# The last expert's down projection in four column units, and the last layer norm in two VectorE operations per 512 columns

## What was changed

The down weights of the last expert are loaded as four units of 1024 hidden rows by 512 columns. Each gives complete columns: TensorE multiplies a unit into one bank (two halves of 256 columns on the two partition halves), ScalarE and VectorE copy a half each, TensorE scatters these columns for both row tiles while it goes on with the next unit, and VectorE adds them and takes their statistics. Within a partition, a row of a unit is now 2 KB of consecutive DRAM where it was 16 KB. The scatter of the sample rows comes last instead of first. The hidden columns of this expert keep their natural order. The last layer norm is (x - mean) * gain and then x * inverse deviation + bias, both on VectorE, per 512 columns; ScalarE takes only the square roots, one for both row tiles and one for the sample rows. The stores go out per 512 columns. The last pair leaves the loops of SyncE and ScalarE. If further pairs run, the statistics are taken again after them.

```diff
@@ -126,6 +126,10 @@
         def ring_slot(s):
             return low[:, s, :] if s < 4 else high[:, s - 4, :]
 
+        def by_block(slot):
+
+            return slot.rearrange("p (k n) -> p k n", k=8)
+
         def slot_of(m):
 
             return (m + 3) % 8
...
@@ -399,11 +403,16 @@
                             s = slot_of(m)
                             sp.wait_ge(w_used, i * UNITS + (W_FREE + m - 7))
                             rows = (FF if part == 2 else D) // 4
-                            src = wt[experts[a], q * rows:(q + 1) * rows, :].rearrange("(p k) n -> p (k n)", p=P)
-                            sp.dma_start(ring_slot(s), src).then_inc(landed[s], 16)
-
-            with sp.Fori(0, NPAIR) as i:
+                            if last and m >= UNITS - 4:
+                                src = wt[experts[a], :, 512 * q:512 * q + 512].rearrange("(k p) n -> p k n", p=P)
+                                sp.dma_start(by_block(ring_slot(s)), src).then_inc(landed[s], 16)
+                            else:
+                                src = wt[experts[a], q * rows:(q + 1) * rows, :].rearrange("(p k) n -> p (k n)", p=P)
+                                sp.dma_start(ring_slot(s), src).then_inc(landed[s], 16)
+
+            with sp.Fori(0, NPAIR - 1) as i:
                 expert_pair(i, (i * 2, i * 2 + 1))
+            expert_pair(NPAIR - 1, (E - 2, E - 1), last=True)
             sp.wait_ge(plan_ready, 1)
             pairs = sp.value_load(plan[0:1, 0:1], min_val=0, max_val=NOVP)
             with sp.If(pairs > 0):
@@ -417,15 +426,15 @@
             for a, par in enumerate((ln2g, ln2b)):
                 for nn in range(4):
                     sp.dma_start(ln2q[32 * nn:32 * nn + 32, a, :], par[512 * nn:512 * nn + 512].partition_broadcast(32)).then_inc(ln2q_in, 16)
-            sp.wait_ge(y_ready, 1)
-            sp.dma_start(y[0:P, :], acc[:, 0, :]).then_inc(y_out, 16)
-            sp.wait_ge(ys_ready, 1)
-            for nn in range(4):
-                sp.dma_start(y[2 * P:2 * P + NS, 512 * nn:512 * nn + 512], acc_s[32 * nn:32 * nn + NS, :]).then_inc(y_out, 16)
-            for n, cols in ((2, slice(0, D // 2)), (3, slice(D // 2, D))):
-                sp.wait_ge(y_ready, n)
-                sp.dma_start(y[P:2 * P, cols], acc[:, 1, cols]).then_inc(y_out, 16)
-            sp.wait_ge(y_out, 16 * 7)
+            for tt in range(2):
+                for c in range(4):
+                    sp.wait_ge(y_ready, 4 * tt + c + 1)
+                    sp.dma_start(y[P * tt:P * tt + P, 512 * c:512 * c + 512], acc[:, tt, 512 * c:512 * c + 512]).then_inc(y_out, 16)
+                if tt == 0:
+                    sp.wait_ge(ys_ready, 1)
+                    for nn in range(4):
+                        sp.dma_start(y[2 * P:2 * P + NS, 512 * nn:512 * nn + 512], acc_s[32 * nn:32 * nn + NS, :]).then_inc(y_out, 16)
+            sp.wait_ge(y_out, 16 * 12)
 
 
         @block.gpsimd
@@ -890,6 +899,46 @@
                                            wt[:, kk, 512 * nn:512 * nn + 512], start=(k == 0), stop=(k == 7))
                     mm.then_inc(w_used, 1)
 
+            def down_last(i):
+
+                pe.wait_ge(hid_ready, i * 2 + 2)
+                for j in range(4):
+                    mm = pe.transpose(psum[6][:, P * j:P * (j + 1)], hid[:, P * j:P * (j + 1)], ident[:, :])
+                mm.then_inc(hid_tr, 1)
+                pe.wait_ge(hid_ev, i * 2 + 2)
+                pe.wait_ge(ob_act, i * 2 + 2)
+                pe.wait_ge(ob_dve, i * 2 + 2)
+                pe.wait_ge(pick_ev, i + 1)
+                for c in range(4):
+                    if c >= 2:
+                        pe.wait_ge(lob_act, c - 1)
+                        pe.wait_ge(lob_dve, c - 1)
+                    wt = by_block(unit(i, 20 + c))
+                    for k in range(8):
+                        for half in range(2):
+                            mm = pe.matmul(psum[4 + c % 2][64 * half:64 * half + 64, 0:256], hidt[:, k % 4, k // 4, :],
+                                           wt[:, k, 256 * half:256 * half + 256], start=(k == 0), stop=(k == 7))
+                    mm.then_inc(w_used, 1)
+                    if c:
+                        scatter_last(i, c - 1)
+                scatter_last(i, 3)
+                for nn in range(4):
+                    mm = pe.matmul(psum[4][32 * nn:32 * nn + 32, :], pick_t[:, 2 * P:2 * P + 32], ob[:, 512 * nn:512 * nn + 512], start=True, stop=True)
+                mm.then_inc(sc_mm, 1)
+
+            def scatter_last(i, c):
+
+                if c < 3:
...
@@ -909,10 +958,12 @@
                 pick_transposed(i, first)
                 down(i, 0, not last)
                 expert(i, 1)
-                if not last:
+                if last:
+                    down_last(i)
+                else:
                     gather(i + 1)
-                down(i, 1, not last)
-                scatter(i)
+                    down(i, 1)
+                    scatter(i)
 
             pe.wait_ge(picked, 1)
             pair(0, first=True)
@@ -1058,32 +1109,41 @@
                         act.activation(in_four(out), by_four(psum[4 + tt][0:m, :]), ACT.Identity, bias=bias, scale=scale).then_inc(x1_ready, 1)
             act.sem_inc(ob_act, 1)
 
-            def pair(i):
+            def pair(i, last=False):
                 for a in range(2):
                     act.wait_ge(w_used, i * UNITS + (W_FREE + 12 * a + 8))
-                    act.activation(hid_out, by_two(psum[2 * a][:, :]), ACT.Silu).then_inc(silu, 1)
+                    if last and a:
+                        act.activation(hid, psum[2][:, :], ACT.Silu).then_inc(silu, 1)
+                    else:
+                        act.activation(hid_out, by_two(psum[2 * a][:, :]), ACT.Silu).then_inc(silu, 1)
                     if a == 0:
                         act.wait_ge(pick_tr, i + 1)
                         act.copy(pick_t, psum[7][:, 0:2 * P + 32]).then_inc(pick_ev, 1)
                     act.wait_ge(hid_tr, i * 2 + (a + 1))
                     act.copy(hidt.rearrange("p j f s -> p (j f s)"), psum[6][:, :]).then_inc(hid_ev, 1)
-                    act.wait_ge(w_used, i * UNITS + (W_FREE + 12 * a + 12))
-                    act.copy(ob[64 * a:64 * a + 64, 0:512], psum[4][0:64, :])
-                    act.copy(ob[64 * a:64 * a + 64, 512:1024], psum[4][64:128, :]).then_inc(ob_act, 1)
-
-            with act.Fori(0, NPAIR) as i:
+                    if last and a:
+                        act.activation(spare[:, 2:3], eps, ACT.Sqrt)
+                        for c in range(4):
+                            act.wait_ge(w_used, i * UNITS + (W_FREE + 20 + c + 1))
+                            act.copy(ob[64:128, 512 * c:512 * c + 256], psum[4 + c % 2][0:64, 0:256]).then_inc(lob_act if c < 3 else ob_act, 1)
+                    else:
+                        act.wait_ge(w_used, i * UNITS + (W_FREE + 12 * a + 12))
+                        act.copy(ob[64 * a:64 * a + 64, 0:512], psum[4][0:64, :])
+                        act.copy(ob[64 * a:64 * a + 64, 512:1024], psum[4][64:128, :]).then_inc(ob_act, 1)
+
+            with act.Fori(0, NPAIR - 1) as i:
                 pair(i)
+            pair(NPAIR - 1, last=True)
             act.wait_ge(plan_ready, 1)
             pairs = act.value_load(plan[0:1, 0:1], min_val=0, max_val=NOVP)
             with act.If(pairs > 0):
                 with act.Fori(0, pairs) as j:
                     pair(j + NPAIR)
 
-            for n, (m, row) in enumerate(((mv[:, 0, :], acc[:, 0, :]), (mv[:, 2, :], acc_s), (mv[:, 1, :], acc[:, 1, :]))):
-                act.wait_ge(l_var, n + 2)
-                act.activation(m[:, 2:3], m[:, 1:2], ACT.Sqrt, bias=eps).then_inc(l_std, 1)
-                act.wait_ge(y_shift, n + 1)
-                act.activation(row, row, ACT.Identity, bias=m[:, 0:1], scale=m[:, 3:4]).then_inc(y_norm, 1)
+            act.wait_ge(l_var, 3)
+            act.activation(mv[:, 0:2, 2], mv[:, 0:2, 1], ACT.Sqrt, bias=eps).then_inc(l_std, 1)
+            act.wait_ge(l_var, 4)
+            act.activation(mv[:, 2, 2:3], mv[:, 2, 1:2], ACT.Sqrt, bias=eps).then_inc(l_std, 1)
 
 
         @block.vector
@@ -1482,8 +1542,27 @@
                 dve.tensor_tensor(pick[:, :, :, :], pick[:, :, :, :], wt_at[:, :, bass.ds(p * 2, 2)].unsqueeze(3).broadcast_to([P, 3, 2, CAP]),
                                   ALU.mult).then_inc(weighted, 1)
 
-            def hidden(i, a):
+            def out_part(i, c):
+
+                dve.wait_ge(w_used, i * UNITS + (W_FREE + 20 + c + 1))
+                dve.tensor_copy(ob[64:128, 512 * c + 256:512 * c + 512], psum[4 + c % 2][64:128, 0:256]).then_inc(lob_dve if c < 3 else ob_dve, 1)
+
+            def add_part(i, c):
+
+                for tt in range(2):
+                    part = acc[:, tt, 512 * c:512 * c + 512]
+                    dve.wait_ge(sc_mm, i * N_SC + (2 * c + tt + 1))
+                    dve.tensor_tensor(part, part, psum[6 + tt][:, :], ALU.add).then_inc(sc_ev, 1)
```

(132 more changed lines are left out.)

## The program it belongs to

```python
def moe_ffn(x, router_w, router_b, w_gate, w_up, w_down):
    ...
    y = jnp.zeros((B * T, D), f32)
    for e in range(N_EXPERTS):
        h = jax.nn.silu(xt @ w_gate[e]) * (xt @ w_up[e])
        y = y + combine[:, e:e + 1] * (h @ w_down[e]).astype(f32)
    return y.reshape(B, T, D).astype(x.dtype)

def decoder_layer(x, ...):
    ...
    x = layer_norm(ALPHA * x + merged @ w_o, ln1_g, ln1_b)
    x = layer_norm(ALPHA * x + moe_ffn(x, router_w, router_b, w_gate, w_up, w_down), ln2_g, ln2_b)
    return x, S_new, v_rows
```

## Where the time went without the edit

| | us |
|---|---|
| time, median of 3 runs (lowest to highest) | 1760.95 (1760.64 to 1762.45) |
| time of the profiled execution | 1762.24 |
| span of its profile | 1760.2 |
| TensorE matmul busy | 1646.8 (94%) |
| VectorE busy | 689.1 (39%) |
| ScalarE busy | 385.4 (22%) |
| last down weights landed, from the span's start | 1722.9 |

### Its profile

The page is one execution under the profiler, slowest core; times in us unless marked ns, Lnnn a source line. Parts: engine busy times, 40 slices in busy tenths (PEclk is TensorE's granted clock), DMA queues, the critical chain, the costliest instruction groups (busy, mean ns, idle before and its releaser), DMA issues.

```text
span 1760.2 us, 23765 instructions
## 1 busy us (share of the span) xinstructions
PE 1646.8 (94%) x10379; PEld 1106.8 (63%) x10379; DVE 689.1 (39%) x940; ACT 385.4 (22%) x389; POOL 38.3 (2%) x70
## 2 busy tenths in 40 slices
PE   9999999999999999998999999898998998989994
PEld 9999999988999999985343433432434334324421
DVE  5546687654356665454620120120301201203605
ACT  5544555521134433222000000000000000000001
POOL 2000000011000000000000000000000000000000
PEclk9999999998899999999999999999999999999997
DMA  8675555576555666587999999999999999999993
GB/s 240 190 216 149 147 163 154 158 191 176 148 144 150 190 219 186 150 319 309 430 426 428 427 428 429 429 428 429 429 428 428 429 429 429 428 429 429 427 428 145
DMA packets 247231, 541.63 MB, mean 308 GB/s; under 512 B 5849, under 2 KB 218921, under 8 KB 222193
## 3 DMA queue, kind: packets, MB, share of 16 engines
q1 hardware_dynamic: 241584, 527.06, 78.8%
q0 software_dynamic: 3456, 11.25, 2.3%
q10 hardware_dynamic: 2112, 2.16, 0.4%
HBM read 533.53 MB, written 6.91 MB: 307 GB/s over the span
## 4 chain that ended last, share of the span: by engine, by line
PE 81%; DMA 13%; DVE 3%; ACT 1%; issue 1%; ACTq 0%; POOL 0%; DVEq 0%
PE bank L830 16%; PE bank L889 12%; PE bank L549 12%; PE bank L550 12%; PE bank L551 12%; DMA ring_high<-wu 10%; PE bank L811 5%; PE bank L905 3%; DMA ring_low<-wd 2%; PE bank L592 2%; PE bank L701 1%; DVE reg_pk L1432 1%; PE bank L650 1%; PE bank L879 1%; ACT xt L1069 1%
## 5 line engine op out<-in xcount | busy, mean ns | idle before, releaser
L549 PE MATMUL bank<-x_hi,w_hi 128*128 128x264 f32 x1200 | 350.7, 292 | 0.0
L551 PE MATMUL bank<-x_hi,w_lo 128*128 128x264 f32 x1216 | 350.5, 288 | 0.0
L550 PE MATMUL bank<-x_lo,w_hi 128*128 128x264 f32 x1200 | 346.6, 289 | 0.0
L1104 DVE TENSOR_TENSOR w_lo<-ring_low,w_hi 128x2048 fp32r<-128x2048 f32 x107 | 245.1, 2291 | 148.2 <-ACT w_hi L950 147.4
L830 PE MATMUL bank<-ring_high,reg_pk 128*64 128x512 f32 x1024 | 228.4, 595 | 25.8 <-DMA ring_high<-wu 21.4
L830 PE MATMUL bank<-ring_low,reg_pk 128*64 128x512 f32 x1024 | 227.0, 594 | 12.0 <-DMA ring_low<-wu 6.2
L551 PEld LDWEIGHTS bank<-x_hi,w_lo 128*128 128x128 f32 x1216 | 234.7, 193 | 0.0
L950 ACT CAST w_hi<-ring_low 128x2048 fp32r<-128x2048 f32 x107 | 203.4, 1901 | 141.6 <-PE bank L551 96.9
L549 PEld LDWEIGHTS bank<-x_hi,w_hi 128*128 128x128 f32 x1200 | 233.4, 195 | 1.0 <-issue 0.8
L550 PEld LDWEIGHTS bank<-x_lo,w_hi 128*128 128x128 f32 x1200 | 233.2, 194 | 0.1
L830 PEld LDWEIGHTS bank<-ring_high,reg_pk 128*64 128x64 f32 x1024 | 71.4, 137 | 174.7 <-issue 131.1
(11 more groups left out here) (317 smaller groups left out, 1786.4 us busy)
## 6 DMA issues: line engine op xcount, KB each, us to landing
ring_low<-w_in SPq DMA_DIRECT2D x76, 1024.0 KB, 5.8
ring_low<-wg SPq DMA_DIRECT2D x32, 2048.0 KB, 25.5
ring_high<-wg SPq DMA_DIRECT2D x32, 2048.0 KB, 35.3
ring_high<-wu SPq DMA_DIRECT2D x32, 2048.0 KB, 26.3
ring_low<-wu SPq DMA_DIRECT2D x32, 2048.0 KB, 24.4
ring_low<-wd SPq DMA_DIRECT2D x32, 2048.0 KB, 31.4
ring_high<-wd SPq DMA_DIRECT2D x32, 2048.0 KB, 19.9
ring_low<-wo SPq DMA_DIRECT2D x16, 1024.0 KB, 5.9
```

The lines of the kernel that those rows point to most:

```text
L549: pe.matmul(out, hi[k], of_hi[:, k, :], start=(k == 0), stop=False)
L550: pe.matmul(out, hi[k], of_lo[:, k, :], start=False, stop=False)
L551: mm = pe.matmul(out, lo[k], of_hi[:, k, :], start=False, stop=(k == kk - 1))
L1104: dve.tensor_tensor(lo_of(q), raw_of(q), hi_of(q).bitcast(F32), ALU.subtract).then_inc(lo_ready, 1)
```

## Timing with the edit

About level: a run takes 0.39% less time than it did.

| | before | after |
|---|---|---|
| time, median of 5 runs each (lowest to highest), us | 1760.95 (1759.29 to 1762.93) | 1754.75 (1752.53 to 1756.54) |
| time of the profiled execution, us | 1762.24 | 1756.54 |
| span of its profile, us | 1760.2 | 1754.6 |
| ScalarE busy, us | 385.4 | 380.7 |
| VectorE busy, us | 689.1 | 689.9 |

The ratio of after to before is 0.9961, 95% interval 0.9950 to 0.9973: faster by 0.39%. TensorE has 1646.6 us busy against 1646.8. The work is nearly the same; its order is not.

A forecast was written before the change was run, and what follows sets the result against it. It took TensorE, no longer the DMA, to lead by a little up to the last down product, then a serial tail. A tail 10.1 us shorter less 3.3 us lost gave 6.8 us faster, about 1754.0 us, range 1750.8 to 1758.0.

The forecast's parts named there:

- The price before the last product: Up to the end of the last down product: units and scatters end at 1729.9 against 1726.6, a loss of 3.3 us.
- the four scatters that TensorE now runs between the units: Last down projection: four scatters between units 0 to 3, at 0.96 us each, add 3.8 us.
- a first unit at the low clock: Start of the last down projection: the first unit takes 5.35 us, as in the profile before.
- TensorE leads by a little: Last down projection: with scatters between units, TensorE, no longer the DMA, sets the pace by a little.
- at most 2 us later landing: Load of the last down units: 2 KB packets land at most 2 us later, nearly hidden behind TensorE.
- The tail behind the last product: From the last down product to the end: 20.5 us instead of 30.6, so 10.1 us less.
- The last scatters, adds and statistics: First part of the tail: four scatters with their adds and the last statistics take 6.4 us.
- The next step, from the sample add to the reciprocals: Tail, after the last adds: the sample add, its statistics and the aggregates take 2.1 us.
- The sixteen operations of 512 columns: Layer norm in the tail: sixteen operations at 1.23/2 = 0.61 us each, 9.8 us.
- The sample rows and small operations: Last part of the tail: these take 2.2 us.
- ScalarE's passes that disappear: Tail: ScalarE's passes over the rows, and the waits for them, are gone; no separate size given.
- The strongest way to be slower: Last down units: at 282 GB/s the last lands at 1733, TensorE idles to low clock, about 1765 us; slower overall 0.04.

## Review

### Why the prediction was right, and which of its steps missed

The prediction was 1754.0 us, 0.39% faster than the 1760.95 us before; measured were 1754.75 us, ratio 0.9961 (0.9950 to 0.9973). The main cause of the gain is the one it named: each column unit is finished while later weights still come in, so that its scatters, adds and statistics leave the serial tail behind the last down product. The tail gets shorter (from 30.5 to 21.9 us), and the last product ends later (by 2.3 us, counted from the start of the last SiLU).

But the 8.6 us by which the tail shrank have two parts. With the scatters put back behind all four column units, the tail was 26.6 us. So 4.7 us come from scatters, adds and statistics that run while weights still come in. The other 3.9 us need none of that; most of them come from VectorE, which there takes the row statistics between adds, instead of all 4.8 us of them behind the last add. The stages from the last SiLU to the end agree: 53.2 us before, 51.1 us with the scatters put back, 46.7 us with the whole change. With only the eight row statistics put back behind the last add, the stage is 3.6 us longer than with the whole change (50.3 us). The 4.4 and the 3.6 us are not to be added up: the statistics follow the adds, and moved scatters take them along. No run has the statistics between the adds of the kernel before, with its units of whole rows, so whether that part of the gain needs column units is not shown. The prediction did not tell the two parts apart.

**The price before the last product: 3.3 us predicted, 2.3 us measured.** The prediction added the four scatters that TensorE now runs between the units (3.8 us) to a first unit at the low clock (5.35 us) and three more (11.0 us). The scatters and the three units came as priced. The first unit took 3.67 us, at a granted clock of 1.00, and a wait of 0.76 us for the second unit's weights, which was not in the sum, came after it: 1.7 us less and 0.8 us more. That the first unit would run at full clock was luck; in a run with the same TensorE instructions and long rows it took 5.20 us.

What costs these 2.3 us is two limits that lie side by side. With the scatters taken out from between the units, the last product ended only 0.3 us earlier (21.6 instead of 21.9 us after the last SiLU's start), since TensorE then waited for weights. With rows of 16 KB as well, it ended at 19.7 us, as before the change. What long rows alone give back is not shown, because of that run's slow first unit; taking its extra 1.5 us off its 22.4 us gives an estimate of 20.9 us, 1.0 less than with short rows. So neither limit alone carries the price: the slower load by itself gives 21.6 us, TensorE with its scatters about 21. The prediction was right that TensorE leads by a little, and its "at most 2 us later landing" held: with the scatters taken out, the last unit's products began 2.0 us later than in the kernel before. But it took the delay as hidden behind TensorE's work alone, and so did not see that taking that work away would win almost nothing. In the 15 us in which nearly everything loaded was weights, rows of 2 KB came at 387 GB/s and rows of 16 KB at 428. The Trainium skill, "DMA: Bandwidth & Descriptors", section "Why small descriptors are slow (HBM only)", tells of a fixed time per packet and of descriptor data moved for each. The Trainium skill, "DMA: Bandwidth & Descriptors", section "Specifications", puts the smallest transfer for line rate at 512 B; here 2 KB is still 10% below 16 KB, and the measurement decides.

**The tail behind the last product: 20.5 us predicted, 21.9 us measured.** The last scatters, adds and statistics took 6.2 us for 6.4. The next step, from the sample add to the reciprocals, took 2.7 us for 2.1, because a pause was left out of it: between its last add and the next statistics operation VectorE reads the number of further pairs and branches on it. The pause is 0.80 us after and was 0.90 us before:

```profile
1737.48 0.39 DVE L1663 BATCH_NORM_AGGREGATE small<-small 128x2 f32<-128x24 f32 x2 [0.80 <-issue]
```

```profile
1738.47 0.69 DVE L1583 BATCH_NORM_STATS2 small<-xt 128x6 f32<-128x512 f32 x1 [0.90 <-DVE reg_qg L1501]
```

The sixteen operations of 512 columns took 10.6 us for 9.8. The prediction halved a 1024-column multiply or add (1.23 us) to 0.61 us. That fits such an operation, but the new ones are of another kind. First two lines of before, an add of 512 columns and what follows 0.61 us after it, then two of the new operations, 0.66 us from start to start:

```profile
1751.69 0.69 DVE L1605 TENSOR_TENSOR xt<-xt,ring_high 128x512 f32<-128x512 f32 x1
1752.30 1.22 DVE L1608 TENSOR_TENSOR reg_qg<-reg_qg,ring_high 128x1024 f32<-128x1024 f32 x1
```

```profile
1748.98 0.74 DVE L1683 SCALAR_TENSOR_TENSOR reg_qg<-reg_qg,small,ring_high 128x512 f32<-128x512 f32 x1
1749.64 0.74 DVE L1675 SCALAR_TENSOR_TENSOR reg_qg<-reg_qg,small,ring_high 128x512 f32<-128x512 f32 x1
```

For the duration of an fp32 `tensor_tensor` the Trainium skill, "VectorE: DVE Perf Modes", section "The TRN2 errata — SBUF-src ops pay a fixed extra latency per instruction", states 691 ns at 512 columns and 2291 ns at 2048; the trace of before agrees, with 0.69 and 2.29 us. The new `scalar_tensor_tensor` lasts 0.74 to 0.75 us at 512. The sample rows and small operations took 2.4 us for 2.2.

**ScalarE's passes that disappear: named as a gain, no gain by themselves.** The prediction named ScalarE's passes over the rows, and the waits for them, among what goes. Put alone into the kernel before, the new layer norm measured 1.0002 (0.9993 to 1.0012). VectorE was not held up by ScalarE's passes there, since it took the second tile's statistics during ScalarE's first pass. Only after the statistics have moved ahead does that pass lie open: the changed kernel with the old layer norm has a stage 2.1 us longer (48.8 us), with VectorE's reciprocal waiting 1.54 us for ScalarE. The second part of the change is thus worth 2 us with the first and nothing without.

**The sum came out by errors of opposite sign:** 1.0 us too much before the last product and 1.4 us too little behind it. That the total came so close is partly luck.

**The strongest way to be slower did not come.** The prediction allowed for weights at 282 GB/s, the rate of the kernel's first 700 us with their small packets, and for TensorE at the low clock for want of work, which would have given about 1765 us. The rate was 387 GB/s, and the granted clock stayed at 1.00 from 1710 to 1735 us.

### What to carry to other kernels

Where a load ends a kernel, cut its last part so that each piece gives finished outputs, and let everything that needs only those outputs follow piece by piece; the gain is read from the serial tail behind the last piece. Look first at what an engine could do in the gaps between its steps: in part of this gain, statistics between adds, no load was involved. Such a cut shortens the rows that the load reads, so price the load at the new row length, price new operations from rows of their own kind, and see whether two limits lie close together: a TensorE without gaps does not show that less work for TensorE would end sooner. Shortening a pass on one engine pays only where another engine waits for it, and a change elsewhere can create that wait.

### What the runs showed of the hardware

- Weights in rows of 2 KB in DRAM were loaded at 387 GB/s, in rows of 16 KB at 428 GB/s, both with the DMA engines busy throughout. SyncE's queue also stays occupied while it issues the short rows: of the four loads of a 2 MB unit, three took 6.6, 7.5 and 12.2 us to issue and the first 0.38 us, where loads of 16 KB rows took 0.33 us. In the changed kernel the load of the layer norm's parameters so began at 1712.7 instead of 1702.1; nothing waited for it.
- Before the first down unit TensorE paused 1.4 us, ran four transposes in 0.66 us and paused 0.7 us. The first unit then ran at a granted clock of 0.66 in some executions (a mixture of 1.2 and 2.4 GHz, 5.20 to 5.35 us) and of 1.00 in others (2.4 GHz, 3.65 to 3.67 us). The kernel before and the one with the new layer norm alone have identical TensorE programs and fell on either side. There it made no difference: the last unit began 15.91 and 15.89 us after the SiLU, since TensorE was to wait for weights anyway. With column units in rows of 16 KB and the scatters between them there was no such wait, and the last product ended 22.4 us after the SiLU, 0.5 us later than in the changed kernel. The Trainium skill, "TensorE: Matmul & The Clock Gate", section "What's actually happening", says of a kernel's slow start that it varies from run to run for the same kernel; the traces agree, here with a slow stretch near a kernel's end.
